# A two-layer decoder step on one core: the sample's latent attention and key ranking placed between the prompt's expert rows, rows mixed 12 slots behind their dots, all modulations computed first

## The chip, the cores and the metric

The kernel runs on one core of one Trainium2 chip. The metric is device time in microseconds of one execution; lower is better. Three runs of the kernel before gave 5495.0, 5503.19 and 5516.94 us, median 5503.19.

## The reference, cut to what matters

A step of a decoder with two layers works on a prompt of 512 tokens and a sample of 8 sequences of 8 new tokens each (64 rows), width 1024, all in float32. Layer 0 mixes tokens by latent attention (MLA), layer 1 by a sliding window (SWA). After each mixer comes a PEER layer: every token ranks 2 x 128 product keys for each of 8 heads, takes the 16 best of 256 sums, and mixes the 8 x 16 = 128 single-neuron experts found so.

```python
# modulation, per layer, six parts (shift, scale, gate for the mixer and for PEER)
m = silu(c) @ w_mod + b_mod
# sample's latent attention: 4096 cached rows per sequence (32 pages of 128) and the new ones
s = (q_lat . keys_ckv + q_pe . keys_kpe) * MLA_SCALE
o = (softmax(s) @ keys_ckv) @ w_uv ; out = o @ w_o
# PEER, per token: 128 experts e with gates g
act = gelu(einsum('td,thkd->thk', x, u_tab[e]))
out = einsum('thk,thkd->td', g * act, v_tab[e])
```

`u_tab` and `v_tab` have 16384 rows of 4 KB a layer. The prompt's four tiles of 128 tokens need 128 rows of each table per token. The sample's 64 rows are doubled to 128 partitions, each half taking 64 of the experts.

## The kernel before, in words

Every stage is a block of its own, in this order: setup; `modulation` for layer 0's mixer (L206 on: six chunks of `w_mod`, each a 2 MB load, with two buffers, eight products and an addition, then a spread over 128 partitions by a product); `mla`, which projects prompt and sample, attends over the prompt, makes the sample's latent queries, then runs the sample's attention over the cache (`mla_sample`, L807 on) and `project_out` for five tiles; `modulation` again; `peer` of layer 0; `modulation_from_rows`; `swa`; `modulation_from_rows`; `peer` of layer 1; the final norm.

`mla_sample` loops over 8 sequences and 8 groups of 4 pages, plus a short group of the new tokens: 72 units in all. For each unit PE turns the four pages (12 transposes), forms the scores (3 products of 512 columns), turns the probabilities (4 transposes) and multiplies them with the values (4 products of 256 columns). VectorE takes the maximum and ScalarE the exponentials and part of the copies. SyncE reads the page table and issues two loads a page (L852, L853).

`peer` has two parts. `peer_keys` (L1504 on) norms, projects and ranks five tiles. `peer_mix` (L1647 on) works on slots. A slot is one expert place of a tile: one indirect DMA of 128 rows of `u_tab`, one dot per partition on VectorE (L1756), a diagonal of the coefficients on ScalarE (L1880), one indirect DMA of 128 rows of `v_tab`, and on PE the product of the diagonal with the rows, 1024 columns wide (L1921, L1922; I call it a mix). There are 4 x 128 + 64 = 576 slots a layer. The order is written out by hand. GpSimd issues 8 u rows (L1724) and then 8 v rows (L1730) in turn. There are rings of 8 buffers each. The v rows run 18 groups of 8 behind the u rows:

```python
BEHIND = SLOTS + LAG                      # 16 + 2 groups of 8 slots
for it in range(ALL + BEHIND):
    if it < ALL:
        ...
        u_rows(it)                        # 8 x: wait for the dot that frees the buffer, issue
    if it >= BEHIND:
        ...
        v_rows(it - BEHIND)               # 8 x: wait for the mix that frees the buffer, issue
```

So each layer begins with u rows alone and ends with v rows alone. VectorE does 8 dots, then a piece of the next tile's ranking: `rank_head` for one head (L1492 to L1500) after each of 8 groups, `key_numbers` (L1769 to L1777, twice three passes over 2048 columns) and `number` after that. Gelu and coefficients are made once per tile. In layer 0 the v ring first serves as a buffer for the second layer's `w_mod` (L1712): its modulation rows are computed while the first u rows come in, and `modulation_from_rows` reads them back later, adding bias and gain.

Of the kernel before, what the change touches and what calls it, by code (L numbers as in the profile page):

```python
# [22 lines left out]
P = 128  # L23
# [29 lines left out]
PAIRED = HK // 2  # L53
HEAD = 8
# [34 lines left out]
def wait_apart(eng, sem, value, settled):  # L89


    if not isinstance(value, int):
        value = eng.to_reg(value)
    eng.wait_ge(*settled)
    eng.wait_ge(sem, value)


def build(nc, a, o):
    with ExitStack() as ctx:
        def sbuf(stack, name, shape, dt=F32):  # L100
            return stack.enter_context(nc.sbuf_tensor(name, shape, dt))
# [28 lines left out]
        sel = sb("sel", [DB + 1, 2, P])  # L130
        cT = sb("cT", [P, DC, DB + 1])
        mod = sb("mod", [P, 2, 3 * D])
# [4 lines left out]
        def tiles(eng, body):  # L137

            with eng.Fori(0, NTP) as t:
                body(t, 0)  # L140
            body(NTP, 1)

        scratch = nc.dram_tensor("swa_scratch", (DB, DS, H, HD), F32).ap()
        mod_rows = nc.dram_tensor("mod_rows", (DB + 1, 6 * D), F32).ap()
        setup(nc, a, sbuf, sem, bank, x, ident, sel, cT, stat)
        modulation(nc, a, sbuf, sem, bank, cT, sel, mod, 0, 0)
        mla(nc, a, o, sbuf, sem, bank, x, ident, mod, stat, rstd, junk, tiles)
        modulation(nc, a, sbuf, sem, bank, cT, sel, mod, 0, 1)
        peer(nc, a, sbuf, sem, bank, x, ident, mod, stat, rstd, junk, tiles, 0,
             ahead=(cT, mod_rows))  # L150
        renew_semaphores()
        modulation_from_rows(nc, a, sbuf, sem, mod, mod_rows, 1, 0)
        swa(nc, a, o, scratch, sbuf, sem, bank, x, ident, mod, stat, rstd, junk, tiles)
        modulation_from_rows(nc, a, sbuf, sem, mod, mod_rows, 1, 1)
        peer(nc, a, sbuf, sem, bank, x, ident, mod, stat, rstd, junk, tiles, 1)
        final_norm(nc, a, o, sbuf, sem, x, stat, rstd, junk, tiles)


def setup(nc, a, sbuf, sem, bank, x, ident, sel, cT, stat):
# [4 lines left out]
    loaded, zeroed, c_in = sem("su_loaded"), sem("su_zeroed"), sem("su_c_in")  # L164
    e_done, silu_done, cT_ps, cT_done = sem("su_e"), sem("su_silu"), sem("su_cT_ps"), sem("su_cT")
    with nc.Block() as block:
        @block.sync
        def _(sp):
# [3 lines left out]
            sp.dma_start(sel[:], a["k_sel"]).then_inc(loaded, 16)  # L172
            sp.dma_start(x[:, 0:NTP, :], a["x_prompt"].rearrange("b (t p) d -> p (b t) d", p=P)).then_inc(loaded, 16)
            sp.wait_ge(zeroed, 1)
            sp.dma_start(x[0:NS, NTP, :], a["x_sample"].rearrange("b t d -> (b t) d")).then_inc(loaded, 16)
# [10 lines left out]
        def _(dve):  # L186
            ch = Chain(dve, silu_done)
            nc.vector.memset(x[:, NTP, :], 0.0).then_inc(zeroed, 1)
# [17 lines left out]
def modulation(nc, a, sbuf, sem, bank, cT, sel, mod, layer, sub):  # L206
# [14 lines left out]
    with nc.Block() as block:  # L221
        @block.sync
        def _(sp):
            sp.dma_start(bias[:], a["b_mod"][layer:layer + 1, sub * 3 * D:(sub + 1) * 3 * D].to_broadcast([DB + 1, 3 * D])).then_inc(vec_in, 16)
            sp.dma_start(gain[:], g_src.to_broadcast([DB + 1, D])).then_inc(vec_in, 16)
            for n in range(NCH):
                if n >= 2:
                    sp.wait_ge(row_ps, n - 1)
# [1419 lines left out]

# [378 lines left out]
```

## Time and profile before

| | |
|---|---|
| runs | 5495.0, 5503.19, 5516.94 us |
| profiled execution | 5492.06 us, its span 5490.2 us |
| busy share of the span | PE 74%, VectorE 48%, GpSimd 46%, ScalarE 16% |
| moved | 1362.7 MB, of it 1208 MB by the indirect DMAs (queue q0) |
| mean granted TensorE clock | 0.839 of full |

All durations below are of the profiled execution. A timeline line gives start, duration, engine, line and operation, and in brackets the idle time before it and what ended that. "SPq" is a DMA issue by SyncE. A product of float32 data shows as two MATMUL records. GpSimd's DMA_INDIRECT record is the making and issuing of one gather, not its transfer.

### The profile page before, as it was taken

The numbers are of one execution on the slowest core, as the hardware profiler recorded it, in microseconds if no ns is written. First come the engines' busy times: TensorE is split into PE (matmuls) and PEld (weight loads), VectorE is DVE, ScalarE is ACT, GpSimd is POOL, SyncE is SP. The second block draws the span as 40 slices with busy tenths as digits, with TensorE's granted clock in tenths as the row PEclk, the third lists the DMA queues.
The fourth block names the chain that finished last, engine by engine and source line by source line (L and its number), as shares of the span: only waits on it lengthen the run. The fifth ranks groups of instructions, "written<-read, shape, count | busy, mean of one in ns | idle before, by whom it ended". The sixth has DMA issues, their size and how long they took to land. (4 is left out here: it accounts for less than half of the span.)

```text
span 5490.2 us, 49877 instructions
## 1 busy us (share of the span) xinstructions
PE 4062.5 (74%) x11193; PEld 1926.9 (35%) x11193; DVE 2654.7 (48%) x6349; ACT 878.3 (16%) x2261; POOL 2535.1 (46%) x2472
## 2 busy tenths in 40 slices
PE   6777999787617787777899588766017787787898
PEld 2444555334102333333343245334003333333342
DVE  1153333138786556566410236248886565565400
ACT  1122222011001111111121012011001111111121
POOL 0000211000677777777755000000877777777754
PEclk8898999888758888988899775778558888888899
DMA  4001332121999999999998300121899999999986
GB/s 167 6 0 38 81 81 79 62 93 61 382 332 394 390 410 385 408 410 387 409 333 298 134 4 5 47 76 51 305 349 401 395 410 393 409 387 404 404 305 244
DMA packets 488610, 1362.70 MB, mean 248 GB/s; under 512 B 83699, under 2 KB 157501, under 8 KB 488452
## 3 DMA queue, kind: packets, MB, share of 16 engines
q0 software_dynamic: 331776, 1208.11, 57.3%
q1 hardware_dynamic: 156510, 153.30, 8.8%
q14 instruction: 86, 0.70, 0.0%
q8 instruction: 22, 0.36, 0.0%
q10 hardware_dynamic: 216, 0.22, 0.0%
HBM read 1357.02 MB, written 5.87 MB: 248 GB/s over the span
## 5 line engine op out<-in xcount | busy, mean ns | idle before, releaser
L1921 PE MATMUL bank<-px_v,px_d 128*128 128x512 f32 (+1 forms) x2304 | 1331.8, 663 | 881.7 <-DMA px_v<-in_peer_v,px_experts 881.6
L1756 DVE SCALAR_TENSOR_TENSOR px_u<-px_u,h 128x1024 f32<-128x1024 f32 x1152 | 1401.3, 1226 | 972.1 <-DMA px_u<-in_peer_u,px_experts 928.1
L1724 POOL DMA_INDIRECT px_u<-in_peer_u,px_experts x1152 | 1266.8, 1100 | 405.0 <-issue 346.1
L1730 POOL DMA_INDIRECT px_v<-in_peer_v,px_experts x1152 | 1135.1, 985 | 495.1 <-PE bank L1922 248.6
L1922 PE MATMUL bank<-px_v,px_d 128*128 128x512 f32 (+1 forms) x2304 | 1273.4, 636 | 0.0
L1921 PEld LDWEIGHTS bank<-px_v,px_d 128*128 128x128 f32 (+1 forms) x2304 | 460.2, 205 | 1540.7 <-issue 1540.7
L1880 ACT ACTIVATE px_d<-ident,px_coef 128x128 f32<-128x128 f32 x1024 | 408.5, 402 | 2114.5 <-PE bank L1922 2093.3
L1922 PEld LDWEIGHTS bank<-px_v,px_d 128*128 128x128 f32 (+1 forms) x2304 | 467.0, 203 | 652.2 <-issue 652.2
L1621 PE MATMUL bank<-pk_hT,pk_w 128*128 128x512 f32 x512 | 230.0, 603 | 0.0
L1718 POOL MEMSET px_zero<- 128x512 f32 x2 | 1.1, 525 | 394.3 <-POOLq L1528 394.3
L1904 PE MATMUL bank<-px_v,cT 128*9 128x512 f32 x192 | 109.8, 739 | 81.8 <-DMA px_v<-in_w_mod 81.8
L863 POOL COPY sa_qb<-qlT 128x128 f32 (+1 forms) x8 | 2.3, 292 | 334.1 <-PE bank L912 334.0
L1543 POOL TENSOR_TENSOR pk_rms_inv<-pk_squares,stat 128x5 f32<-128x5 f32 x2 | 0.4, 200 | 318.0 <-ACT junk L1554 318.0
L1813 DVE TENSOR_TENSOR px_y<-bank,mod 128x512 f32<-128x512 f32 (+1 forms) x20 | 12.8, 683 | 277.8 <-PE bank L1924 277.8
L1621 PEld LDWEIGHTS bank<-pk_hT,pk_w 128*128 128x128 f32 x512 | 96.9, 194 | 110.2 <-issue 110.2
L1019 DVE TENSOR_REDUCE sa_ntop<-bank 128x1 f32<-128x512 f32 (+1 forms) x72 | 46.1, 640 | 177.0 <-PE bank L908 176.7
L1806 DVE TENSOR_TENSOR px_coef<-px_gelus,px_e 128x128 f32<-128x128 f32 (+1 forms) x12 | 3.2, 268 | 247.6 <-ACT px_gelus L1872 247.1
L932 PE MATMUL bank<-sa_kv,sa_probsT 128*128 128x256 f32 x512 | 120.7, 379 | 0.0
L1256 POOL COPY wt_qs<-qkv 128x1024 f32 x4 | 4.2, 1042 | 239.5 <-POOLq L1299 141.5
L894 PE MATMUL bank<-ident,sa_kv 128*128 128x128 f32 x512 | 92.1, 282 | 29.3 <-DMA sa_kv<-in_cache_mla_kpe 28.9
L1236 PE MATMUL bank<-sp_w,sp_hT 128*128 128x512 f32 x240 | 105.7, 601 | 5.9 <-DVE qkv L1203 5.1
L238 PE MATMUL bank<-m_w,cT 128*9 128x512 f32 x192 | 88.3, 618 | 28.1 <-DMA m_w<-in_w_mod 28.1
(322 smaller groups left out, 4224.5 us busy)
## 6 DMA issues: line engine op xcount, KB each, us to landing
sa_kv<-in_cache_mla_ckv SPq DMA_DIRECT2D x256, 128.0 KB, 2.0
m_w<-in_w_mod SPq DMA_DIRECT2D x12, 2048.0 KB, 8.3
px_v<-in_w_mod SPq DMA_DIRECT2D x12, 2048.0 KB, 19.8
px_u<-in_peer_u,px_experts POOLq DMA_INDIRECT x1152, 6.6
px_v<-in_peer_v,px_experts POOLq DMA_INDIRECT x1152, 6.5
pk_w<-in_peer_w_q SPq DMA_DIRECT2D x32, 512.0 KB, 3.6
sp_w<-in_swa_w_qkv SPq DMA_DIRECT2D x1, 6144.0 KB, 18.4
sa_kv<-in_cache_mla_kpe SPq DMA_DIRECT2D x256, 16.0 KB, 1.7
```

The lines of the kernel that those rows point to most:

```text
L238: last = pe.matmul(bank[n % 2][0:DB + 1, :], cT[:, c, :], w[n % 2][:, c, :], start=(c == 0), stop=(c == DC - 1))
L894: pe.transpose(bank[c][:, j * P:(j + 1) * P], kv[slot][:, j, c * P:(c + 1) * P], ident[:])
L932: last = pe.matmul(out[:, 0:KL], probsT[g % 2][:, j * P:(j + 1) * P], kv[g % KR][:, j, 0:KL], start=(j == 0), stop=(j == GP - 1))
L1236: last = pe.matmul(bank[2 + n][:], hT[:, c, :], w[:, c, n * 512:(n + 1) * 512], start=(c == 0), stop=(c == DC - 1))
L1621: pe.matmul(wide[:], w[p][:, c, :], hT[:, c, 0:SEQ], start=(c == 0), stop=(c == DC - 1))
L1724: pool.indirect_dma_start(ur[r][:], None, u_tab, offset(ap=experts[:, it * RING + r:it * RING + r + 1], axis=0)).then_inc(u_in[r], 16)
L1730: pool.indirect_dma_start(vr[r][:], None, v_tab, offset(ap=experts[:, it * RING + r:it * RING + r + 1], axis=0)).then_inc(v_in[r], 16)
L1756: nc.vector.scalar_tensor_tensor(out=ur[r][:], in0=ur[r][:], scalar=1.0, in1=h2[:, t, :], op0=ALU.mult, op1=ALU.mult, accum_out=dots[:, t, ...
L1880: nc.scalar.activation(diag[r][:, 0:shape.shape[1]], shape[:], ACT.Copy, scale=coef[:, bass.ds(j * ND + r, 1)]).then_inc(S_d, 1)
L1904: last = pe.matmul(bank[4 + odd][0:DB + 1, :], cT[:, c, :], w[odd][:, c, :], start=(c == 0), stop=(c == DC - 1))
L1921: pe.matmul(lo[0:rows, :], diag[r][:, 0:rows], vr[v][:, 0:512], start=False, stop=False)
L1922: pe.matmul(hi[0:rows, :], diag[r][:, 0:rows], vr[v][:, 512:D], start=False, stop=False).then_inc(S_vf, 1)
```

## The change

1. `modulation_rows` computes all 24 chunks of both layers at the start. Four chunks form a round; each is loaded whole (2 MB, two sets of four buffers), and the four go to different 32-partition strips of the array's output. Bias and gain are applied there, and the rows go to DRAM. `load_modulation` then spreads them over the partitions by DMA before each of the four sub-layers, in a block of its own. `modulation` and `modulation_from_rows` go.
2. `mla` keeps the sample's latent queries and new rows in SBUF; `mla_sample` goes, `project_out` in layer 0 and `peer_keys` in layer 0 work on the four prompt tiles only.
3. `peer_mix` becomes `peer_rows`, unrolled slot by slot (`now`) on every engine. Rings have 6 buffers in place of 8, the mix runs 12 slots behind the dot, the diagonal 10. GpSimd's v rows run one group of 8 behind the u rows. Gelu and coefficients are made per group of 8.
4. In layer 0 the 72 units of the sample's latent attention run inside that order, in four steps each, 16 steps in 21 slots; they are done by slot 382. From slot 384 follow the sample's output projection, norm, product keys (one of 16 half-heads in 3 slots), head ranking, and its expert numbers, before its own 64 slots begin at 512.
5. One more `renew_semaphores` after `mla` and one before layer 1's `peer`.

The core of the diff (the schedule, the queues and the steps; waits kept where a queue stands behind them):

```diff
+RING = 6
...
-        modulation(nc, a, sbuf, sem, bank, cT, sel, mod, 0, 0)
...
+        modulation_rows(nc, a, sbuf, sem, bank, cT, mod_rows)
...
-    mla_sample(nc, a, sbuf, sem, bank, ident, ckv, ckvT, kpeT, qlT, qpT, wuv, o_tok)
-    project_out(nc, a["mla_w_o"][0], "mo_", sbuf, sem, bank, x, ident, mod, junk, tiles, o_tok)
+    project_out(nc, a["mla_w_o"][0], "mo_", sbuf, sem, bank, x, ident, mod, junk, NTP, o_tok)
...
+def modulation_rows(nc, a, sbuf, sem, bank, cT, mod_rows):
...
+            for r in range(ROUNDS):
+                for j in range(STRIPS):
+                    pe.wait_ge(w_in[r % 2][j], 16 * (r // 2 + 1))
+                if r >= 2:
+                    pe.wait_ge(S_row, STRIPS * (r - 1))
                 for c in range(DC):
...
+                    for j in range(STRIPS):
+                        last = pe.matmul(bank[STRIPS * (r % 2) + j][strip(j), :], cT[:, c, :], w[r % 2][j][:, c, :],
+                                         start=(c == 0), stop=(c == DC - 1))
+                last.then_inc(S_ps, 1)
...
+def peer_rows(nc, a, sbuf, sem, bank, x, ident, mod, junk, stat, layer, h2, best, key, ranks, mod_rows, landed, latent=None):
...
+    RG = 8
+    RU, RV, RD = RING, RING, 8
...
+    DIAG_AT, MIX_AT = 10, 12
+    ST = NTP * HK - HK
...
+        def latent_steps(now):
+            return range(-(-16 * now // 21), min(-(-16 * (now + 1) // 21), 4 * (PARTS + 1)))
...
+        @block.gpsimd
...
+            for g in range(GROUPS + 1):
+                if g < GROUPS:
...
+                    for slot in range(g * RG, (g + 1) * RG):
+                        if slot >= RU:
+                            pool.wait_ge(S_uf, slot - RU + 1)
+                        rows(u_tab, ur[slot % RU], slot, u_in[slot % RU])
+                if g >= 1:
+                    for slot in range((g - 1) * RG, g * RG):
+                        if slot >= RV:
+                            pool.wait_ge(S_vf, slot - RV + 1)
+                        rows(v_tab, vr[slot % RV], slot, v_in[slot % RV])
...
+        @block.vector
...
+            for now in range(ALL + MIX_AT + 1):
+                if now < ALL:
+                    dot(now)
+                if now == 4:
+                    gate(0)
+                if now % RG == 1 and RG <= now <= ALL + RG:
+                    coefs(now // RG - 1)
+                t, at = divmod(now, HK)
+                if at == MIX_AT - 1 and 1 <= t <= NTP:
+                    add(t - 1, mod[0][:, 2 * D:3 * D], P)
+                if t + 1 < (NT if latent is None else NTP):
+                    if 16 <= at < 16 + 8 * PH and at % 8 == 0:
+                        rank(t + 1, at // 8 - 2)
+                    if at == 80:
+                        key_numbers(t + 1, 0)
+                    if at == 84:
+                        key_numbers(t + 1, 1)
...
+                if latent is not None:
+                    for k in latent_steps(now):
+                        latent_step(k)
+                    sample_step(now)
...
+        @block.tensor
...
+            for now in range(ALL + MIX_AT + 1):
+                if 0 <= now - MIX_AT < ALL:
+                    mix(now - MIX_AT)
+                if latent is not None:
+                    for k in latent_steps(now):
+                        latent_step(k)
+                    sample_step(now)
```

A latent step on PE is one of: 0, the transposes of four pages, after their loads; 1, the scores, after ScalarE's three copies of step 0; 2, the values of the unit before, after ScalarE's copy of its turned probabilities; 3, the transposes of the probabilities, after ScalarE's exponentials, which wait for VectorE's maximum. VectorE's own step 1 stands behind the dot of the same slot and waits for PE's scores. After each sequence VectorE joins its nine parts (`join`, eight passes over up to 2304 columns).

## Rows read from the trace of the kernel before

**Rows 1.** SyncE's timeline: start, duration, line, DMA; the first issue of each stage

```profile
14.44 0.30 SPq L224 DMA_DIRECT2D m_bias<-in_b_mod  x1
...
92.03 0.35 SPq L397 DMA_DIRECT2D mp_qn<-in_mla_q_norm  x1
...
483.11 0.26 SPq L842 DMA_DIRECT2D sa_pages<-in_page_table  x1
...
996.40 1.04 SPq L1071 DMA_DIRECT2D mo_w<-in_mla_w_o  x2
...
1157.45 0.53 SPq L1532 DMA_DIRECT2D x<-x  x1
...
1361.92 0.34 SPq L1703 DMA_DIRECT2D px_iota<-in_k_iota  x1
...
3047.88 0.35 SPq L291 DMA_DIRECT2D n_bias<-in_b_mod  x1
...
3077.93 0.33 SPq L1152 DMA_DIRECT2D sp_b<-in_swa_b_qkv  x1
...
3815.74 0.34 SPq L1703 DMA_DIRECT2D px_iota<-in_k_iota  x1
...
5470.46 0.33 SPq L1943 DMA_DIRECT2D fn_g<-in_final_g  x1
```

**Rows 2.** Windows: stretch, length; busy PE, PEld, DVE, ACT, POOL; clock, DMA, GB/s

```profile
35.00:45.00 10.00, 8.92 (x22) 1.80 (x21) 0.68 (x1) 0.00 (x0) 0.00 (x0) 1.00 0.92 333
...
490.00:990.00 500.00, 439.21 (x2022) 279.38 (x2023) 178.45 (x408) 121.29 (x296) 78.09 (x61) 0.97 0.28 76
...
4200.00:5100.00 900.00, 710.19 (x1402) 299.33 (x1402) 528.32 (x930) 147.93 (x356) 691.16 (x685) 0.86 1.02 399
```

**Rows 3.** GpSimd's timeline in layer 1: the first u gather of two successive groups

```profile
4408.69 0.94 POOL L1724 DMA_INDIRECT px_u<-in_peer_u,px_experts  x1 [0.30 <-issue]
...
4429.17 0.94 POOL L1724 DMA_INDIRECT px_u<-in_peer_u,px_experts  x1 [0.30 <-issue]
```

**Rows 4.** Time from issue to landing: L1724 from 4480 to 4560, L1730 from 5220 to 5460

```profile
DMA to landing us min/median/max: 6.4/6.6/6.8
...
DMA to landing us min/median/max: 4.2/5.3/6.3
```

**Rows 5.** PE's timeline in layer 1: one burst of eight mixes, its first three

```profile
4302.76 2.05 PE L1921 MATMUL bank<-px_v,px_d 128*128 128x512 f32 x2 [5.61 <-DMA px_v<-in_peer_v,px_experts]
...
4306.31 1.91 PE L1921 MATMUL bank<-px_v,px_d 128*128 128x512 f32 x2
...
4309.20 1.02 PE L1921 MATMUL bank<-px_v,px_d 128*128 128x512 f32 x2
...
4310.92 1.02 PE L1921 MATMUL bank<-px_v,px_d 128*128 128x512 f32 x2
```

**Rows 6.** Timeline of VectorE and GpSimd in layer 1: dot, head ranking, key numbers, a gather

```profile
4403.86 1.23 DVE L1756 SCALAR_TENSOR_TENSOR px_u<-px_u,h 128x1024 f32<-128x1024 f32 x1
...
4405.01 0.42 DVE L1492 TENSOR_TENSOR cand<-best 128x256 f32 x1
...
4408.60 0.17 DVE L1500 COPY all_places<-head_place 128x16 uint32 x1
...
3975.90 2.29 DVE L1775 TENSOR_TENSOR px_hot<-px_ijf,px_iota 128x2048 f32<-128x2048 f32 x1
...
3976.37 2.63 POOL L1724 DMA_INDIRECT px_u<-in_peer_u,px_experts  x1 [0.30 <-issue]
```

**Rows 7.** PE's timeline in the sample's attention: one unit, and the next scores' end

```profile
604.10 0.44 PE L894 MATMUL bank<-ident,sa_kv 128*128 128x128 f32 x2 [0.43 <-DMA sa_kv<-in_cache_mla_kpe]
...
605.90 1.89 PE L932 MATMUL bank<-sa_kv,sa_probsT 128*128 128x256 f32 x8
607.63 1.02 PE L906 MATMUL bank<-sa_kt,sa_qb 128*128 128x512 f32 x2
...
610.49 0.66 PE L920 MATMUL bank<-ident,sa_probs 128*128 128x128 f32 x4
```

More of the change, by code:

```diff
@@ L89, in wait_apart @@
 def wait_apart(eng, sem, value, settled):
[L92 to L93 removed]
+    if isinstance(value, int):
+        eng.wait_ge(sem, value)
+        return
+    value = eng.to_reg(value)
     eng.wait_ge(*settled)
@@ L223, in _, with load @@
         def _(sp):
[L224 to L228, printed above, removed]
-                sp.dma_start(w[n % 2][:], w_src[:, :, n * 512:(n + 1) * 512]).then_inc(w_in[n % 2], 16)
+            def load(r):
+                for j in range(STRIPS):
+                    ls, n, layer, sub = chunk(r * STRIPS + j)
+                    src = a["w_mod"][layer][:, sub * 3 * D + n * 512:sub * 3 * D + (n + 1) * 512]
+                    sp.dma_start(w[r % 2][j][:], src.rearrange("(c p) n -> p c n", p=P)).then_inc(w_in[r % 2][j], 16)
@@ new lines, in _ @@
+            load(0)
+            for q in range(STRIPS * ROUNDS):
+                ls, n, layer, sub = chunk(q)
+                r, j = divmod(q, STRIPS)
+                src = a["b_mod"][layer:layer + 1, sub * 3 * D + n * 512:sub * 3 * D + (n + 1) * 512]
+                sp.dma_start(bias[strip(j), r, :], src.to_broadcast([N, 512])).then_inc(vec_in, 16)
+                if q in scaled:
+                    g = a["ln1_g" if sub == 0 else "ln2_g"][layer:layer + 1, (n - 2) * 512:(n - 1) * 512]
+                    sp.dma_start(gain[strip(j), r, :], g.to_broadcast([N, 512])).then_inc(vec_in, 16)
@@ L255, in _ @@
         @block.vector
         def _(dve):
-            dve.wait_ge(vec_in, 32)
-            for n in range(NCH):
-                dve.wait_ge(row_ps, n + 1)
-                part = slice(n * 512, (n + 1) * 512)
-                nc.vector.tensor_tensor(rows[:, part], bank[n % 2][0:DB + 1, :], bias[:, part],
-                                        ALU.add).then_inc(row_done, 1)
-            dve.wait_ge(row_done, NCH)
-            nc.vector.scalar_tensor_tensor(out=rows[:, D:2 * D], in0=rows[:, D:2 * D], scalar=1.0, in1=gain[:],
-                                           op0=ALU.add, op1=ALU.mult).then_inc(scaled, 1)
@@ L1074, in _ @@
         def _(pe):
-            for t in range(NT):
+            for t in range(n_tiles):
                 if t >= 2:
@@ L1082, in _ @@
                     last.then_inc(S_tps, 1)
-            for t in range(NT):
+            for t in range(n_tiles):
                 pe.wait_ge(S_t, 2 * t + 2)
@@ L1096, in _ @@
         def _(act):
-            for t in range(NT):
+            for t in range(n_tiles):
                 for half in range(2):
@@ L1104, in _ @@
         def _(dve):
-            for t in range(NT):
+            for t in range(n_tiles):
                 if t:
@@ L1603, in _ @@
         def _(pe):
-            for t in range(NT):
+            for t in range(n_tiles):
                 pe.wait_ge(S_n, 2 * t + 2)
@@ L1931, in peer_mix @@
+            for now in range(ALL + MIX_AT + 1):
+                if 0 <= now - MIX_AT < ALL:
+                    mix(now - MIX_AT)
+                if latent is not None:
+                    for k in latent_steps(now):
+                        latent_step(k)
+                    sample_step(now)
     s.close()
```

1112 lines of the change are left out of this document (561 added, 551 removed).

## The prediction

> **What bounds the kernel now.** I read SyncE's timeline first, because each stage begins with an issue there: it cuts the span into pieces [rows 1]. The two stages that gather expert rows take 1686.0 us (1361.92 to 3047.88) and 1654.7 us (3815.74 to 5470.46), 61% of the span. The sample's attention takes 513.3 us (483.11 to 996.40), and DMA is nearly idle in it, at a share of 0.28 with PE at 88% [rows 2]. In the gathering stages it is the other way round: DMA at 1.02, PE at 79% and at a mean clock of 0.86 [rows 2]. So two stages with different limits stand one behind the other, and laying one over the other is worth at most the shorter one.
>
> GpSimd's timeline says what sets the pace of the gathers. Two groups of eight slots begin 20.48 us apart, 1.28 us for each of 16 gathers, and the gathers wait for nothing but their own issue [rows 3]. Neither dots nor mixes hold them up, because 8 buffers and a mix that runs 18 groups behind leave slack. GpSimd itself has none: whatever makes it wait for a buffer lengthens the group by as much.
>
> **What is removed.** The sample's attention: -513. The fifth tile of layer 0's output projection: 996.40 to 1157.45 is 161.0 us, less 77.6 for a modulation like that from 14.44 to 92.03 [rows 1], leaves 83; about 10 of it is the first load, a fifth of the rest is -15. The fifth tile of the key ranking: the stage is 204.5 us [rows 1], of which eight head rankings of 3.76 us [rows 6] do not depend on the tiles, so -35 at most, and nothing if PE's products set the pace; the ranking itself is the larger half, so I take -26.
>
> **Modulations.** Before: two blocks of 77.6 us and two reloads of 30.05 [rows 1], 215 us. After: 24 chunks of 2.1 MB at 333 GB/s [rows 2] are 151 us, with 10 for the last additions and stores 161. That is the lower end. If the four strips run one after another, a chunk is 8 products of 0.86 us (half of a warm mix, 4309.20 to 4310.92 [rows 5]), 24 of them 165, plus 25 for the first round's load and 10: 200. No row shows strips side by side; I take the middle, 180. The Trainium skill ("TensorE: Matmul & The Clock Gate", Part 3 on packing small matmuls) says that matmuls on different column tiles overlap, three of them at 2.38 times the speed; by it the stage would be 161 and the total 19 us lower, and no run here shows it yet. Four spreading loads replace the reloads, which make 13 loads and eight passes in 30 us: between 5 and 20 each, I take 12. Together 228, so +13, between -33 and +65. Two more renewals of semaphores: 0 to 10 us, taken as 3. The second layer's chunks also leave the first gathers' DMA; that is in the group sums below.
>
> The fixed part is -513 - 15 - 26 + 13 + 3 = **-538**.
>
> **Layer 1's gathers: a loop closes.** With 6 buffers and groups of 8, the seventh v row of a group waits for the mix of the first, and the eighth for that of the second, both issued in the same group. On GpSimd the whole next group is queued behind these two waits. So a group lasts: 8 u issues (8 x 1.28 = 10.2), landing of the first v row, two mixes, the last issue (1.28). Landing took 6.6 us with a full queue and between 4.2 and 6.3 (median 5.3) where gathers came every 1.7 us [rows 4]. Here the queue runs empty at the end of a group and fills again, so I take 6.0. The mixes come after a pause: PE has done the last eight long before. After 5.61 us idle the first mix took 3.55 us and the second 2.89, at the 1.2 GHz level, the third 1.72 at 2.4 GHz [rows 5]; I take 3.55 and, for the second, 2.3, because the fall and rise are not tied to the burst. Sum with 0.1 for signals: 10.2 + 6.0 + 3.55 + 2.3 + 0.1 + 1.28 = **23.4**. The ends are 20.5 (the present pace [rows 3], if landing and mixes fit into it) and 24.6 (6.6 and 2.89).
>
> A ranking of 3.76 us [rows 6] now stands between the first and second dot of its group, and the eighth u row waits for the second dot: landing 5.0, dot 1.2, ranking 3.76, dot 1.2 is 11.2 against 7 x 1.28 = 9.0, so 2.2 later; about 0.6 comes back because the queue is emptier: 25.0. Before, the same ranking was hidden by whole groups of 8 buffers. Half the key numbers is three passes of 2.29 us [rows 6] and 0.8 of small ones: 6.1 later, 29.5; the other half falls mid-group and is covered. There are 36 plain groups, 32 with a ranking, 4 with key numbers: 842 + 800 + 118 = 1760. With 18 to the first gather (the first tile's key numbers) and 25 for the last mixes and additions 1803: **+148**. The u-only beginning and v-only end of the old order are gone in this count.
>
> **Layer 0's gathers.** The 72 units fill the first 382 slots, 48 groups. A full unit costs PE 6.39 us (604.10 to 610.49 [rows 7]); 64 of them, and 8 short ones at about a quarter, are 422 us, 8.8 a group. Eight warm mixes are 13.7. PE: 22.5. DMA: 20.5 for the rows, and the pages' share 0.28 x 500 us [rows 2] is 140 us, 2.9 a group: 23.4. Both are near the loop's own 23.4, and they share one order: PE's step 1 waits for ScalarE, VectorE's for PE, PE's step 3 for VectorE. I take 24 for a plain group. In a ranking group the dot after the ranking also stands behind a latent step, the v rows come some 3 us later than PE is ready, and PE pauses: 27.5. With key numbers 31. 21 x 24 + 24 x 27.5 + 3 x 31 = 1257, and eight joins at 4 us (about 7 on VectorE, partly covered) 32. The ends are 23.4 and 32 a group (the slow rival). The other 24 groups: six with the output projection at 25, six in which VectorE ranks a half-head every three slots at 26.5, twelve at 23.4, 10 for the sample's key numbers: 600. With the same 43 at both ends 1932: **+246**.
>
> **Sum.** 5492 - 538 + 148 + 246 = 5348, **5350 us**, against the profiled execution's 5492.06, which lies 0.2% under the median 5503; I do not correct for that. What is gained is the attention stage; three quarters of it go back into groups that no longer run at GpSimd's pace.
>
> **Rivals.**
> 1. *No loop.* If rows land after 4.2 us and PE stays warm, 10.2 + 4.2 + 1.72 + 1.72 + 1.4 = 19.2 is under 20.5, and groups stay near the present pace: layer 1 1519, layer 0 48 x 23.4 + 24 x 21 + 53 = 1680. Total 4812. For it: 4.2 does occur [rows 4]. Against it: after each pause PE is at half clock [rows 5], and rankings stand in the way. Chance 0.12.
> 2. *PE cools in the latent groups* (the other side). If PE waits some 5.6 us for the late v rows, as before the burst in [rows 5], the next two mixes cost 3.0 us more: 22.5 + 5.6 + 3.0, with joins about 32 a group, 245 us more: 5590. It decides from 30 us a group on, where the gain is gone. For it: every engine of the chain is in one order. Against it: the units fill PE's pauses; in the old attention stage the clock was 0.97 [rows 2]. Chance 0.14.
> 3. *GpSimd is held up by VectorE.* During a pass of 2.29 us one gather took 2.63 us to issue instead of 0.94 [rows 6, 3]. If the six gathers after each ranking take 1 us more, 2.4 of it hidden by the wait for the mix, 69 groups with rankings or key numbers cost 3.6 us more: 250, total 5600. Against it: the same gathers beside dots and rankings in the steady part keep to 1.28 [rows 3]. Chance 0.10. The Trainium skill ("SBUF — State Buffer", section "SBUF: two separate sides") says that a VectorE copy in a two-port mode locks GpSimd out of the port through which it writes descriptors, and that a tensor_tensor does not; the one long gather stands beside a TENSOR_TENSOR and so differs from the second half, and by the page the 2.4 us passes would cost nothing and the total stay at the forecast.
> 4. *The units do not hide at all*, because a wait in one order makes each step's chain visible: the attention's 513 us return, and the total is about 5860. Against it: the chain's parts are short and steps lie 1.3 slots apart. Chance 0.04.
>
> **How the numbers follow.** The forecast's case has 0.60; its own range, with landing from 5.0 to 6.6 and the ends of the modulations, is 5230 to 5460. The range for all reaches up to the second and third rival and down between the forecast and the first: 5150 to 5600. About 0.5%, 5475 to 5531, is what a measurement can tell from no change. Faster takes nearly all of 0.60 and the 0.12, less the forecast case's upper edge: 0.69. Slower: most of rivals 2 to 4 and a little of the edge: 0.20. Same: 0.11.
>
> **What would show it.** In the profile after: v gathers in layer 1 waiting for PE's mixes, twice a group, 2 to 4 us in all; groups of 23 to 25 us; bursts of eight mixes whose first two are cold; DMA share near 0.9 there instead of 1.02. In layer 0 PE above 85% busy at a clock near 1 and groups of 24 to 28 us up to slot 382. I am wrong if layer 1's groups stay at 20.5, or if latent groups pass 30.

## The result, and the profile after

The changed kernel takes 5556.51 us (median of 4 runs, 5552.92 to 5564.12) against 5502.67 before (5495.0 to 5516.94): a ratio of 1.0097, interval 1.0074 to 1.0120. It is **slower by 1%** where 5350 was forecast, and lies within the range of 5150 to 5600 but on the other side of "no change". The profiled execution took 5556.81 us, its span is 5554.6.

SyncE's timeline of the changed kernel, the first issue of each stage, as [rows 1] for before:

```profile
14.46 9.70 SPq L246 DMA_DIRECT2D mr_w<-in_w_mod  x4
...
173.86 0.34 SPq L308 DMA_DIRECT2D mod_prompt<-mod_rows  x1
...
195.21 0.35 SPq L402 DMA_DIRECT2D mp_qn<-in_mla_q_norm  x1
...
586.42 1.00 SPq L828 DMA_DIRECT2D mo_w<-in_mla_w_o  x2
652.39 0.34 SPq L308 DMA_DIRECT2D mod_prompt<-mod_rows  x1
659.32 0.40 SPq L1298 DMA_DIRECT2D pk_w<-in_peer_w_q  x1
...
830.75 0.35 SPq L1510 DMA_DIRECT2D px_iota<-in_k_iota  x1
...
2861.09 0.34 SPq L308 DMA_DIRECT2D mod_prompt<-mod_rows  x1
...
2882.13 0.33 SPq L909 DMA_DIRECT2D sp_b<-in_swa_b_qkv  x1
...
3386.87 0.34 SPq L308 DMA_DIRECT2D mod_prompt<-mod_rows  x1
...
3407.84 0.53 SPq L1293 DMA_DIRECT2D x<-x  x1
...
3612.14 0.35 SPq L1510 DMA_DIRECT2D px_iota<-in_k_iota  x1
...
5535.66 0.33 SPq L1991 DMA_DIRECT2D fn_g<-in_final_g  x1
```

Layer 0's rows now take 2861.09 - 830.75 = 2030.3 us, 344 more than before; layer 1's 1923.5, 269 more. Everything else fell from 2149.5 to 1600.8 us. So 549 us were saved, and 613 were given back in the gathers.

The two gathering stages in the windows view (stretch, length, busy PE, PEld, VectorE, ScalarE, GpSimd, clock, DMA share, GB/s), layer 0 and layer 1:

```profile
862.00:2840.00 1978.00, 1590.23 (x4661) 768.74 (x4660) 1020.12 (x2129) 514.46 (x1218) 1283.59 (x1141) 0.90 0.93 329
...
3640.00:5520.00 1880.00, 1151.85 (x2275) 473.47 (x2276) 856.62 (x1654) 200.06 (x660) 1285.02 (x1143) 0.79 0.89 319
```

In layer 1 nothing is full any more: DMA 0.89 where it was 1.02 [rows 2], PE 61%, GpSimd 68%. GpSimd's waits in layer 1 say why (what waited for what: us in total, times, longest):

```profile
POOL px_v L1551 <- PE bank L1877: 170.8, 135, 4.4
...
POOL px_u L1551 <- DVE px_u L1581: 136.3, 62, 5.4
```

In the steady part of the kernel before, gathers waited for nothing but their own issue [rows 3]. One plain group of layer 1 shows the loop, on GpSimd and on PE (start, duration, engine, line, in brackets the idle time before and what ended it):

```profile
3992.05 0.94 POOL L1551 DMA_INDIRECT px_u<-in_peer_u,px_experts  x1 [0.30 <-issue]
...
4002.82 1.00 POOL L1551 DMA_INDIRECT px_v<-in_peer_v,px_experts  x1 [0.30 <-issue]
...
4012.86 0.94 POOL L1551 DMA_INDIRECT px_v<-in_peer_v,px_experts  x1 [2.10 <-PE bank L1877]
4014.57 0.94 POOL L1551 DMA_INDIRECT px_v<-in_peer_v,px_experts  x1 [0.78 <-PE bank L1877]
4015.82 0.94 POOL L1551 DMA_INDIRECT px_u<-in_peer_u,px_experts  x1 [0.30 <-issue]
```

```profile
4008.86 2.05 PE L1876 MATMUL bank<-px_v,px_d 128*128 128x512 f32 x2 [8.03 <-DMA px_v<-in_peer_v,px_experts]
4010.70 1.88 PE L1877 MATMUL bank<-px_v,px_d 128*128 128x512 f32 x2
4012.41 1.04 PE L1876 MATMUL bank<-px_v,px_d 128*128 128x512 f32 x2
```

The first v row is issued 10.8 us after the group began and mixed 6.0 later; the mix is a cold one of 3.55 us, at the 1.2 GHz level after 8.03 us of idle PE; then GpSimd issues the seventh v row, and one mix later the eighth. The sum is 23.8 us for 8 slots, against 20.48 [rows 3].

The table below is worked out from GpSimd's timeline, as a mean over groups 1 to 70 of a layer. The pitch runs from the first u gather of a group of 8 slots to that of the next. The plain groups of layer 1 leave out the first group of each tile. "Longer" is the sum of what its 16 issues took beyond 0.94 us; "for dots" and "for mixes" is idle time beyond 0.30 before u and v gathers. Sixteen undisturbed issues are 19.9 us (16 x 1.244), and with the other three columns they make the pitch.

| changed kernel | groups | pitch | longer | for dots | for mixes |
|---|---|---|---|---|---|
| layer 1, plain | 30 | 24.95 | 2.39 | 0.21 | 2.46 |
| layer 1, with a ranking | 32 | 27.20 | 3.26 | 2.83 | 1.23 |
| layer 1, with key numbers | 4 | 32.27 | 7.29 | 5.07 | 0 |
| layer 1, all | 70 | 26.36 | 3.01 | 1.68 | 1.78 |
| layer 0, with units | 47 | 28.59 | 3.05 | 2.84 | 2.81 |
| layer 0, after them | 23 | 26.32 | 2.87 | 0.69 | 2.84 |

The waits were forecast. The column "longer" was not, at least not as a regular part of each group.

### The profile page after: what moved, and what is told of

It reads as the page before. It is cut to its first block and busy times, and to the rows that moved or that the text cites. A ratio compares the mean times of both kernels' runs of the same rounds, so it can differ in the third digit from the quotient of the medians.

```text
span 5554.6 us, 41706 instructions
## 1 busy us (share of the span) xinstructions
PE 3896.2 (70%) x11081; PEld 1879.6 (34%) x11081; DVE 2569.7 (46%) x6419; ACT 974.8 (18%) x2603; POOL 2643.8 (48%) x2407
## 3 DMA queue, kind: packets, MB, share of 16 engines
q8 instruction: 75, 1.23, 0.1%
## 5 line engine op out<-in xcount | busy, mean ns | idle before, releaser
L1551 POOL DMA_INDIRECT px_v<-in_peer_v,px_experts x1152 | 1320.7, 1146 | 682.4 <-PE bank L1877 417.8
L1780 ACT ACTIVATE px_d<-ident,px_coef 128x128 f32<-128x128 f32 x1024 | 344.2, 391 | 1401.4 <-DVE px_coef L1591 1384.6
L1662 DVE TENSOR_REDUCE px_ntop<-bank 128x1 f32<-128x512 f32 (+1 forms) x72 | 46.0, 639 | 387.0 <-PE bank L1899 386.4
L1908 PE MATMUL bank<-px_room 128*128 128x256 f32 x512 | 123.3, 384 | 0.0
L270 PE MATMUL bank<-mr_w,cT 128*9 128x512 f32 x384 | 53.6, 721 | 98.9 <-DMA mr_w<-in_w_mod 98.9
L1908 PEld LDWEIGHTS bank<-px_room 128*128 128x128 f32 x512 | 99.7, 195 | 44.0 <-issue 33.5
L1888 PE MATMUL bank<-ident,px_room 128*128 128x128 f32 x512 | 92.6, 283 | 24.3 <-DMA px_room<-in_cache_mla_kpe 24.3
L1897 PE MATMUL bank<-px_room,qlT 128*128 128x512 f32 x128 | 77.7, 692 | 26.4 <-ACT px_room L1794 26.4
L1809 ACT COPY px_room<-bank 128x512 f32<-128x512 f32 (+1 forms) x72 | 39.6, 549 | 313.3 <-PE bank L1916 277.8
L1581 DVE DVE_READ_ACCUMULATOR px_u<-px_u,h 128x1 f32 x1152 | 94.0, 82 | 0.0
```

Of the source, the lines that this page charges most:

```text
L270: last = pe.matmul(bank[STRIPS * (r % 2) + j][strip(j), :], cT[:, c, :], w[r % 2][j][:, c, :], start=(c == 0), stop=(c == DC - 1))
L1551: pool.indirect_dma_start(ring[:], None, table, offset(ap=experts[:, slot:slot + 1], axis=0)).then_inc(landed, 16)
L1581: nc.vector.scalar_tensor_tensor(out=u[:], in0=u[:], scalar=1.0, in1=h2[:, tile_of(slot), :], op0=ALU.mult, op1=ALU.mult, accum_out=dots[: ...
L1662: kd.step(nc.vector.tensor_reduce(ntop[:, b % 2, g:g + 1], src, AX_X, ALU.max, negate=True))
L1780: nc.scalar.activation(diag[slot % RD][:, 0:shape.shape[1]], shape[:], ACT.Copy, scale=coef[:, slot % KEEP:slot % KEEP + 1]).then_inc(S_d, 1)
L1888: pe.transpose(bank[2 + c][:, j * P:(j + 1) * P], page[:, j, c * P:(c + 1) * P], ident[:])
```

## The experiments

Two theories stood: the loop (GpSimd asks for 8 rows in a row out of 6 buffers, and so waits for mixes and dots), and the hold (VectorE's dots hold up the issue of gathers).

**Eight buffers for v rows.** 

> Edit: the ring of v rows has 8 buffers in both layers (6 in the changed kernel), the ring of u rows 8 in layer 1 and still 6 in layer 0. Nothing else moves. In the changed kernel a group of 16 gathers in layer 1 lasts 16 x 1.244 us, plus issues that take longer than 0.94 (3.0 us a group), plus waits for dots (1.7) and for mixes (1.8). Theory 1 (the loop between GpSimd and PE through 6 buffers is what lengthens the groups): the waits go, layer 1's groups fall to 20.5 to 21.5 us, its gathers from 1923 to about 1540; in layer 0 the wait for mixes (2.8 a group) goes, between 70 and 200 us; total 4970 to 5100. Theory 2 (the longer issues, VectorE's dots holding GpSimd up, are the larger part and stay): layer 1's groups 22.9 or more, total near 5230. Theory 3 (the transfers set the pace, at a DMA share of 0.89): total within 30 us of 5556.

```diff
-    RU, RV, RD = RING, RING, 8
+    RU, RV, RD = (RING if latent is not None else 8), 8, 8
```

Measured: 5208.45 us. Layer 1's groups fell from 26.36 to 22.56 us, all of the waits gone and 2.64 of longer issues left; layer 0's from 27.84 to 26.51. There the waits for mixes went from 2.8 to 0 and those for dots rose from 2.1 to 3.5, since u rows still have 6 buffers (in layer 1, where they have 8, that wait is gone). So the loop is shown. The total lies between the two theories, because the hold remains: 22.56 us is above the 20.5 to 21.5 of the first and just under the 22.9 of the second.

**The two kinds of row in turn.** 

> Edit: rings stay at 6; GpSimd issues one u row and one v row in turn, the v row 10 slots behind the u row, in place of 8 and 8. Theory 1 (the loop comes from asking for 8 rows in a row out of 6 buffers): a buffer is asked for again some 15 us after its last gather was issued, landing and mix take about 8, so no gather waits for a mix and hardly one for a dot; layer 1's groups of eight slots 20.5 to 21.5 us, layer 0's with latent units 24 to 26, the others 21 to 22.5; total about 4870 (4780 to 4980). Theory 2 (VectorE's dots hold GpSimd up): one dot of 1.23 us falls into every pair of gathers, half of them hit an issue, up to 4 us a group longer; layer 1's groups 24, total about 5230.

```diff
-            for g in range(GROUPS + 1):
...
-                    for slot in range(g * RG, (g + 1) * RG):
...
-                        rows(u_tab, ur[slot % RU], slot, u_in[slot % RU])
...
-                    for slot in range((g - 1) * RG, g * RG):
...
-                        rows(v_tab, vr[slot % RV], slot, v_in[slot % RV])
+            for now in range(ALL + 10):
+                if now < ALL:
...
+                    rows(u_tab, ur[now % RU], now, u_in[now % RU])
+                if now >= 10:
+                    slot = now - 10
...
+                    rows(v_tab, vr[slot % RV], slot, v_in[slot % RV])
```

Measured: 4980.83 us, with the same 6 buffers. The windows view of this run, layer 0 and layer 1:

```profile
862.00:2560.00 1698.00, 1524.44 (x4659) 732.38 (x4660) 1035.02 (x2125) 513.61 (x1214) 1290.29 (x1139) 0.97 1.02 382
3367.00:4940.00 1573.00, 1124.04 (x2266) 386.44 (x2267) 882.99 (x1654) 198.77 (x658) 1223.84 (x1142) 0.97 1.00 380
```

Layer 1's groups take 22.04 us with next to no waits and 2.16 of longer issues. In layer 0 groups with units take 24.1; over the stretch PE is busy 90% and DMA at 1.02. That is the overlap that was meant: both resources in use at once. The granted clock is 0.97 in both layers, where it was 0.90 and 0.79 in the changed kernel; the mixes now come one at a time with short pauses. The total is 1 us above the upper end of what theory 1 gave. Layer 1's groups, and those of layer 0 after the units (23.5 us), lie above its 21.5 and 22.5; the longer issues are left.

**The units ahead of the slots.** 

> Edit: in layer 0 all steps of the 72 units of the sample's attention run ahead of the first dot on every engine, in place of 16 steps in 21 slots; all else as in the changed kernel. It prices what the overlay hides and what it costs. Theory 1 (the units are hidden but for the longer groups): the stage alone takes about 500 us, the first 48 groups fall from 28.6 to 26.3 us, as the groups without units have now, so 110 come back; total about 5950. Rival A (the units cost the groups nothing): about 6050. Rival B (the units are not hidden at all): the groups fall to 18, total about 5556.

```diff
+            for k in range(4 * (PARTS + 1) if latent is not None else 0):
+                latent_step(k)
             for now in range(ALL + MIX_AT + 1):
...
-                    for k in latent_steps(now):
-                        latent_step(k)
                     sample_step(now)
```

Measured: 6060.56 us. The gathers stop from 857.5 to 1439.3 us for the units, 582 us, and the first 47 groups fall from 28.59 to 26.88, 80 us. So laying the units between the rows saves 504 us net, and their own price is 1.7 us a group. The total is that of rival A, the groups moved by most of what theory 1 gave them, and the stage took 80 us more than either had allowed. The attention was hidden; it is not what lost the time.

**The dot's second operand in PSUM.** 

> Edit: in layer 1 the dot reads its second operand (the tile's normed tokens) from PSUM, where ScalarE copies it once per tile; the u row still comes from SBUF and the product goes there. Layer 0 is unchanged. Theory 2 (a gather whose issue falls into a dot waits for the dot's end, because both of the dot's operands are in SBUF): the share of issues over 1.1 us falls from 0.22 to near 0, 3.0 us a group to under 1, and layer 1's groups by 1 to 2.5 us; total 5380 to 5480. Theory 1 alone (the loop's waits, and the longer issues come from something else): issues stay as they are, total 5540 to 5570. Third possibility: issues get short and the waits for dots and mixes take their place, total within 40 us of 5556 with the longer issues gone from the trace.

```diff
+                for n in range(2):
+                    last = nc.scalar.copy(bank_pairs[1 + t % 3][:, n * 512:(n + 1) * 512], h2[:, t, n * 512:(n + 1) * 512])
...
-                nc.vector.scalar_tensor_tensor(out=u[:], in0=u[:], scalar=1.0, in1=h2[:, tile_of(slot), :], op0=ALU.mult, op1=ALU.mult,
+                nc.vector.scalar_tensor_tensor(out=u[:], in0=u[:], scalar=1.0, in1=bank_pairs[1 + tile_of(slot) % 3][:], op0=ALU.mult, op1=ALU.mult,
```

Measured: 5479.68 us, 77 less. This is the run that shows the hold, so first the changed kernel without it, VectorE and GpSimd (the "..." stand for what lies between in time):

```profile
3997.94 1.23 DVE L1581 SCALAR_TENSOR_TENSOR px_u<-px_u,h 128x1024 f32<-128x1024 f32 x1 [12.88 <-DMA px_u<-in_peer_u,px_experts]
...
3999.22 1.23 DVE L1581 SCALAR_TENSOR_TENSOR px_u<-px_u,h 128x1024 f32<-128x1024 f32 x1
```

```profile
3997.03 0.94 POOL L1551 DMA_INDIRECT px_u<-in_peer_u,px_experts  x1 [0.30 <-issue]
3998.27 1.71 POOL L1551 DMA_INDIRECT px_u<-in_peer_u,px_experts  x1 [0.30 <-issue]
4000.28 0.98 POOL L1551 DMA_INDIRECT px_u<-in_peer_u,px_experts  x1 [0.30 <-issue]
```

The gather of 3998.27 falls into a dot, and takes 0.77 us more; it ends 0.81 us after that dot, which ended at 3999.17. The next gather begins shortly before the end of a dot and loses almost nothing (0.98). With the operand in PSUM:

```profile
3993.52 1.22 DVE L1587 SCALAR_TENSOR_TENSOR px_u<-px_u,bank 128x1024 f32<-128x1024 f32 x1
...
3994.80 1.22 DVE L1587 SCALAR_TENSOR_TENSOR px_u<-px_u,bank 128x1024 f32<-128x1024 f32 x1
```

```profile
3994.34 0.94 POOL L1555 DMA_INDIRECT px_v<-in_peer_v,px_experts  x1 [0.30 <-issue]
3995.59 0.93 POOL L1555 DMA_INDIRECT px_v<-in_peer_v,px_experts  x1 [0.31 <-issue]
```

Both gathers begin in the middle of a dot, and neither is held.

The same goes for all gathers, as the timelines of GpSimd and VectorE show side by side. In layer 1 of the changed kernel 431 gathers begin while a dot runs, and 250 of them take over 1.1 us: each of these ends 0.80 to 0.83 us after its dot. Only 12 others take as long, all begun in the first two passes of the key numbers, and they end the same 0.8 us after the pass. With the operand in PSUM 514 gathers begin in a dot, and none of them takes over 1.1 us; the 14 gathers of that layer that do begin in other VectorE operations with two inputs in SBUF. In layer 0 of the changed kernel it is 262 of 430, and 261 of them end that same 0.8 us after their dot; so dots hold gathers up there just as often. Seven more begin in the sample's joins (TENSOR_TENSOR, L1684) and take 2.15 to 3.30 us.

Over layer 1, the groups of instructions on GpSimd (busy, mean ns of one, idle before and what ended it) and its waits in that run:

```profile
L1555 POOL DMA_INDIRECT px_v<-in_peer_v,px_experts x570 | 547.7, 961 | 412.1 <-PE bank L1894 281.0 <-issue 131.1
L1555 POOL DMA_INDIRECT px_u<-in_peer_u,px_experts x568 | 536.3, 944 | 295.8 <-issue 150.1 <-DVE px_u L1587 145.7
```

```profile
POOL px_v L1555 <- PE bank L1894: 281.0, 140, 4.5
```

The mean issue of u rows fell to 944 ns, from 1102 in the changed kernel's layer 1, and "longer" from 3.01 to 0.23 us a group. The pitch fell by 1.15 us only, because the waits for mixes grew from 1.78 to 3.36: in the loop GpSimd that comes sooner waits longer. What the second theory gave came out, though at the edge of its ranges: 1.15 us of 1 to 2.5, a total of 5479.68 of 5380 to 5480. The waits that grew are those of the third possibility, whose total (within 40 us of 5556) did not come. The Trainium skill ("SBUF — State Buffer", section "SBUF: two separate sides") says that VectorE and GpSimd share a port pair which the one that starts first holds for its whole instruction, and that this concerns a VectorE operation with two inputs in SBUF beside a GpSimd operation that reads SBUF. The trace agrees as far as a dot holds a gather, whose record has the row numbers (px_experts) as an input: 0.94 us in the middle of a dot with one input in PSUM, up to 1.99 with both in SBUF. That a running gather holds a dot is not seen: the dot at 3999.22 takes its usual 1.23 us beside the rest of the held gather.

**PE kept busy between groups.** 

> Edit: the changed kernel; in layer 1 PE does 8 products of 512 columns into an unused bank after the last mix of each group (about 6.9 us of the 8 to 14 us in which it would stand idle); their result is not used. Theory 1 (the loop's price includes the first two mixes at half clock, 3.55 and up to 2.9 us instead of 1.72 each): the waits for mixes fall by 2.2 us in 36 plain groups and by 1.2 in 32 ranking groups, layer 1's gathers by about 115 us, total 5440 (5420 to 5480). Rival (the clock is not on the path, landing and dots are): total 5540 to 5570. If the extra products run into the next mixes: up to 100 us above 5556.

```diff
+                if latent is None and slot % RG == RG - 1:
+                    for _ in range(8):
+                        pe.matmul(bank[2][:], ident[:], h2[:, 0, 0:512], start=True, stop=True)
```

Measured: 5527.61 us, 29 less. PE's timeline after the extra products, in two plain groups and in a group with a ranking:

```profile
4435.93 1.10 PE L1876 MATMUL bank<-px_v,px_d 128*128 128x512 f32 x2 [1.74 <-DMA px_v<-in_peer_v,px_experts]
...
4458.60 1.10 PE L1876 MATMUL bank<-px_v,px_d 128*128 128x512 f32 x2 [1.83 <-ACT px_d L1780]
```

```profile
4303.76 2.05 PE L1876 MATMUL bank<-px_v,px_d 128*128 128x512 f32 x2 [2.98 <-DMA px_v<-in_peer_v,px_experts]
```

In 23 of 30 plain groups the first mix now begins at 2.4 GHz, where 29 of 30 began at 1.2 GHz before, and the pitch fell from 24.95 to 23.48 us. The fall lies where the first two mixes lie: from the first mix's start to the issue of the eighth v row it was 6.05 us and is 4.54. Groups with a ranking stayed at 27.0: PE pauses there for 3.0 to 4.4 us after the extra products, and in 26 of 32 the first mix is at 1.2 GHz again. So the cold mixes are part of the loop's price, 1.5 us in a plain group. The total lies between what the theory gave (up to 5480) and the rival (from 5540). The expectation was too large: it took 2.2 us in a plain group and counted the ranking groups too; and layer 0, which the edit leaves alone, came out 0.2 us a group longer in this run.

**The ranking after the eighth dot.** 

> Edit: the changed kernel; VectorE ranks a head after the eighth dot of a group instead of after the first, in both layers; all else equal. The forecast put 1.6 us on a ranking group because the eighth u row waits for the second dot, which stands behind the ranking; measured were 2.2 more than a plain group. Theory (that wait is the reason): the waits for dots in ranking groups fall from 2.8 to near 0.3 us, the waits for mixes rise to those of plain groups, ranking groups of layer 1 fall from 27.2 to 25.0 us (70 us in all), those of layer 0 by 1 to 2 (30 to 60); total 5425 to 5460. Rival (the ranking costs by holding GpSimd up, wherever it stands): groups with a ranking stay at 27, total 5540 to 5570.

```diff
-                    if 16 <= at < 16 + 8 * PH and at % 8 == 0:
+                    if 16 <= at < 16 + 8 * PH and at % 8 == 7:
```

Measured: 5435.24 us, 121 less. Ranking groups of layer 1 went from 27.20 to 24.28 us: the wait for dots fell from 2.83 to 0.03, the wait for mixes rose from 1.23 to 2.67, and the longer issues fell from 3.26 to 1.69. In layer 0 groups with units and a ranking fell from 29.0 to 27.5. The ranking is a price of its place, between the first and the second dot, and it costs nothing at the end of the group (plain groups of this run take 24.9).

**Interleaved, with the operand in PSUM.** 

> Edit: the interleaved order of gathers (a u row and a v row in turn, 10 slots apart) together with the dot's second operand in PSUM in layer 1. Theory 1 and 2 together: without loop and without longer issues a group of layer 1 falls from 22.0 to 20.0 us if the issues alone set the pace, 20.5 if the transfers do; 72 groups, 110 to 145 us less than the interleaved order alone; total 4840 to 4875. If the transfers are the bound at 22: within 20 us of 4981.

The edit is that of the second and the fourth run together. Measured: 4875.65 us (4874.01 to 4878.79, 4 runs) against 5504.89 before (7 runs), a ratio of 0.8858, interval 0.8843 to 0.8873. That is 1 us above the upper end of the first expectation (4840 to 4875). Layer 1's window and GpSimd's u gathers:

```profile
3367.00:4835.00 1468.00, 1107.41 (x2259) 382.72 (x2260) 872.04 (x1650) 198.84 (x654) 1089.12 (x1139) 0.98 1.02 407
```

```profile
L1556 POOL DMA_INDIRECT px_u<-in_peer_u,px_experts x569 | 544.6, 957 | 184.7 <-issue 144.7 <-DVE px_u L1587 40.0
```

Layer 1's groups take 20.55 us in the mean and 19.93 in the median, which is 16 bare issues; DMA is at 1.02 as in the kernel before.

**More buffers as well.** 

> Edit: as the run before it, and 8 buffers for v rows in both layers, 8 for u rows in layer 1. In the interleaved order layer 0's groups still wait 0.6 to 1.3 us for mixes, 65 us in all. Theory 1: these waits go; but PE is at 96% of the time there, and what PE cannot do earlier comes back as another wait: 10 to 50 us less than the run before it, total 4800 to 4860. Rival (PE sets layer 0's pace): no difference within 15 us.

The edit adds that of the first run. Measured: 4876.81 us (4868.36 to 4879.38), ratio 0.8863, interval 0.8848 to 0.8877: no difference to the run before it. Layer 0's groups with units go from 24.0 to 23.8 us. The windows view of a stretch with units:

```profile
862.00:1800.00 938.00, 914.47 (x2935) 465.19 (x2933) 597.93 (x1222) 369.73 (x787) 730.41 (x636) 0.99 1.03 389
```

The rival's number came, but that PE sets the pace is not shown. PE is busy for 97% of this stretch, DMA is at 1.03, and GpSimd waits for only 0.6 of 23.8 us, with 3.4 of longer issues in the rest. All three are near full there, and the run does not say which of them sets the pace.

**Narrow dots.** 

> Edit: the changed kernel, in both layers the dot covers only the first 128 of 1024 columns (7/8 of every dot product is left out); gathers, mixes, rankings and the sample's units are as before. In layer 0 the other operand can't go to PSUM, whose eight banks the units and mixes use, so this stands for it there; layer 1 shows what a shorter dot does beside the longer issues, against the run with the operand in PSUM (groups 25.2 us). Theory (the longer issues are dots holding GpSimd up, in layer 0 as well): in layer 0 they fall from 3.0 us a group to under 1, its groups from 27.8 to between 25.5 and 26.5; layer 1's groups to 24 to 25, since the waits for dots shorten too; total 5240 to 5340. Rival (layer 0's groups are set by PE and the units' order whatever GpSimd does): layer 0's groups stay within 0.7 us of 27.8, total 5400 to 5450.

```diff
-                nc.vector.scalar_tensor_tensor(out=u[:], in0=u[:], scalar=1.0, in1=h2[:, tile_of(slot), :], op0=ALU.mult, op1=ALU.mult,
+                nc.vector.scalar_tensor_tensor(out=u[:, 0:P], in0=u[:, 0:P], scalar=1.0, in1=h2[:, tile_of(slot), 0:P], op0=ALU.mult, op1=ALU.mult,
```

Measured: 5304.68 us, 252 less. The longer issues fell to 0.5 us a group in layer 0 and 0.3 in layer 1. Layer 0's groups went from 27.84 to 26.25 us, inside what the theory gave, and GpSimd's waits there moved to the mixes (241.6 us in the changed kernel):

```profile
POOL px_v L1551 <- PE bank L1877: 377.0, 183, 12.9
```

So the longer issues come from dots in layer 0 too, as the timelines under the fourth run showed, and PE's side of the loop takes up part of what they leave. Layer 1's groups are at 24.38, 0.8 below the run with the operand in PSUM. By that measure shorter dots, apart from the hold, are worth 0.8 us; with the same in layer 0, the hold there is some 0.8 us a group, 58 us in all, and at most the whole 1.6 (113 us). This share is an estimate.

Together, layer 1 gives a table of two by two (pitch in us):

| | dots hold GpSimd up | operand in PSUM |
|---|---|---|
| 8 and 8 out of 6 buffers | 26.36 | 25.21 |
| in turn | 22.04 | 20.55 |

The loop costs 4.3 to 4.7 us a group of 8 slots, the hold 1.2 to 1.5.

## Why the prediction was wrong

Its steps, one by one (us):

| step | forecast | measured |
|---|---|---|
| sample's attention | -513 | -513, the stage is gone |
| projection tile | -15 | -17 (83 to 66.0) |
| ranking tile | -26 | -33 (204.5 to 171.4) |
| modulations | +13 | +14.5 |
| renewals | +3 | within 2 |
| fixed part | -538 | -549 |
| layer 1's gathers | +148 | +269 |
| layer 0's gathers | +246 | +344 |

**The fixed part held**, one term by luck. The modulation stage took 159.4 us (14.46 to 173.86) instead of 180, while the four loads took 21.4, 6.9, 21.0 and 21.0, 70 instead of 48. The stage is at its lower end, 161, because four strips run at once. (The term's own lower end, -33, adds up to -34; nothing hangs on it.) PE's timeline shows 32 records of 512 columns in 5.80 us, 0.18 each, where a record of a warm mix takes 0.43 (1.72 for four [rows 5]):

```profile
89.48 5.80 PE L270 MATMUL bank<-mr_w,cT 128*9 128x512 f32 x32 [13.72 <-DMA mr_w<-in_w_mod]
```

The rule of the Trainium skill that the prediction weighed ("TensorE: Matmul & The Clock Gate", Part 3) would have given 161 us for it, and the trace agrees: 0.43 to 0.18 is 2.4 times, here with four strips.

**The loop held**, in its place, its members and its waits: two v gathers a group wait for the first two mixes. Forecast were 2.9 us of waits in a plain group (23.4 less 20.5), measured 2.67. In a ranking group 4.5 and 4.06. In the plain group shown above the cold first mix was 3.55 us, as taken. Over the 30 plain groups the first mix took 3.19 us in the mean (over 3 us in 27 of them) and the second 2.01, 0.65 less than the 3.55 and 2.3 of the forecast; what lies between the mixes and the issue of the eighth v row took 0.85 instead of 0.1. The two errors cancel, which is luck.

**What failed is the pace of the issues**, "8 u issues (8 x 1.28 = 10.2)". It was read off the steady stretch of the kernel before, where gathers and dots run in step, 1.28 us each:

```profile
4419.22 1.23 DVE L1756 SCALAR_TENSOR_TENSOR px_u<-px_u,h 128x1024 f32<-128x1024 f32 x1
...
4420.50 1.23 DVE L1756 SCALAR_TENSOR_TENSOR px_u<-px_u,h 128x1024 f32<-128x1024 f32 x1
```

```profile
4420.28 0.98 POOL L1730 DMA_INDIRECT px_v<-in_peer_v,px_experts  x1 [0.30 <-issue]
4421.56 0.97 POOL L1730 DMA_INDIRECT px_v<-in_peer_v,px_experts  x1 [0.31 <-issue]
```

A gather in step begins shortly before a dot ends and waits for almost nothing. Of 685 gathers between 4200 and 5100, 9% took over 1.1 us, and their mean was 1.009. In the changed kernel the dots come in bursts after a wait, the gathers meet them out of step, and 22% of 723 take over 1.1, mean 1.125 (4000 to 5200). That is 2.4 us beyond 0.94 in a plain group of layer 1, 3.3 with a ranking and 7.3 with key numbers, where the forecast's 1.28 a gather holds 0.6. Term by term, in the mean of layer 1's groups (us):

| | 8 u issues | landing | two mixes and signals | last issue | pitch |
|---|---|---|---|---|---|
| plain, forecast | 10.2 | 6.0 | 5.95 | 1.28 | 23.4 |
| plain, changed kernel | 11.41 | 6.25 | 6.05 | 1.24 | 24.95 |
| plain, operand in PSUM | 10.15 | 6.47 | 6.15 | 1.24 | 24.0 |
| ranking, changed kernel | 13.94 | 5.66 | 6.36 | 1.24 | 27.20 |
| ranking, operand in PSUM | 12.76 | 5.57 | 6.28 | 1.24 | 25.85 |

The term that was mis-sized is the u issues, by 1.2 of the 1.5 us, and with the hold gone it measures what was forecast. For a ranking group the forecast had 12.4 in that place (10.2 and 2.2). With the hold taken away plain groups take 24.0 us and ranking groups 25.9, within 0.6 and 0.9 of the forecast 23.4 and 25.0. The ranking's place was priced at 1.6 us and cost 2.9 with the longer issues that come with it (27.20 to 24.28).

In layer 0 the units were priced at 0.6 us in a plain group (24 less 23.4), with 0.7 for the joins (32 us over 48 groups), and cost 1.7 (27.40 to 25.74, with and without units). Ranking groups came out at 29.0 instead of 27.5. The 23 groups after the units took 26.3 each instead of 25, mostly by the same longer issues of 2.9.

**The rivals.** The first (no loop) fell, and the second (PE cools in latent groups) too: groups of 28.6 and not 32, at a clock of 0.90 over the stretch. The third was the right mechanism with the wrong culprit and a wrong argument against it. It blamed the rankings and key numbers and dismissed the dots. The key numbers do hold gathers up (12 of the long ones in layer 1), but the rankings don't: with the dot's operand in PSUM the issues of ranking groups take no longer than 0.94 us. It dismissed the dots because "the same gathers beside dots and rankings in the steady part keep to 1.28"; but that pace was already one in step with the dots. The forecast and this rival were taken as alternatives with 0.60 and 0.10, where nothing kept both from happening: 5350 and some 77 (layer 1's hold) and 58 to 113 (layer 0's) reach 5485 to 5540. By the prediction's own test ("I am wrong if layer 1's groups stay at 20.5, or if latent groups pass 30") neither happened, and still the sign was wrong: the margin was 153 us, and 144 groups that each take 1.1 us more use it up. Of its other signs, the DMA share (0.89) and the waits (2.67 and, in ranking groups, 4.06 us) came; layer 1's groups (26.36, not 23 to 25) and layer 0's with units (28.59, not 24 to 28) passed their ranges, and PE there was busy for 85% at a clock of 0.92, not near 1 (862 to 2200).

Not settled: how layer 0's excess splits between the hold and the order of the units. That dots hold gathers up there is shown; what it costs is not. The narrow dot also shortens the waits for dots, and the operand could not go to PSUM there, where the units use the banks.

## What to carry to other kernels

A ring smaller than the batch that one queue asks for in a row closes a loop through the engine that empties it; asking for the two kinds of row in turn took 576 us off the same work with the same buffers. A pace read off a steady stretch belongs to the order of that stretch: ask what kept two engines in step before using it in another order. Where a rival can hold together with the forecast, add its price to the range, and don't weigh it as an alternative.

## What was not expected of the hardware

- A gather that GpSimd begins to issue while a dot runs is held: it ends 0.8 us after the dot and takes up to 1.05 us more than 0.94, when both of the dot's operands are in SBUF, and it is not held at all when one is in PSUM (0.94 us in the middle of a dot). The same shows in the key numbers' three passes over 2048 columns in the kernel before (4200 to 5100): six gathers begun in the first pass, a TENSOR_TENSOR, took 1.91 to 2.94 us, six in the second, another, 2.02 or 2.03, six in the third, a TENSOR_REDUCE with one operand, 0.94. One of the six sets:

```profile
4235.53 2.29 DVE L1775 TENSOR_TENSOR px_hot<-px_ijf,px_iota 128x2048 f32<-128x2048 f32 x1
4237.86 2.29 DVE L1776 TENSOR_TENSOR px_hot<-px_hot,key 128x2048 f32<-128x2048 f32 x1
4240.19 2.29 DVE L1777 TENSOR_REDUCE px_num<-px_hot 128x128 f32<-128x2048 f32 x1
```

```profile
4236.00 2.63 POOL L1730 DMA_INDIRECT px_v<-in_peer_v,px_experts  x1 [0.30 <-issue]
4238.94 2.03 POOL L1724 DMA_INDIRECT px_u<-in_peer_u,px_experts  x1 [0.30 <-issue]
4241.27 0.94 POOL L1724 DMA_INDIRECT px_u<-in_peer_u,px_experts  x1 [0.30 <-issue]
```

  The Trainium skill's sentence that the prediction quoted, by which a tensor_tensor does not hold up the writing of descriptors ("SBUF — State Buffer", in the part "Who interferes with whom" of "SBUF: two separate sides"), differs from these numbers, and they decide. The prediction went by that sentence alone; the one named under the fourth run, on two inputs in SBUF, stands in the same section and fits them.
- GpSimd's bare issue is 1.244 us a gather. In layer 1 of the interleaved run with the operand in PSUM, where the groups keep to that pace, DMA moved 407 GB/s at a share of 1.02: GpSimd and DMA are full together there.
- After the extra products, PE's next mix began at 2.4 GHz when PE had stood idle for 1.74 or 1.83 us, and at 1.2 GHz after 2.98.
